# The second gate's weights in four 4 KB runs a partition and transfer, in place of one run of 16 KB

## The chip, the cores and the metric

The kernel runs on all 8 cores of one Trainium2 chip. Every core computes 64 of the 512 tokens with all weights, and no core waits for another. The metric is the device time of the slowest core in microseconds (us); lower is better. The kernel before takes 844.71 us (median of 3 runs, 844.60 to 844.96).

## The reference

One layer of a hybrid block over 512 tokens of width 2048, all in float32. `mod = silu(c) @ w_ada + b_ada` gives six vectors of 2048: shift, scale and gate for each of two sub-layers. The part that matters here is the second sub-layer:

```python
h2 = modulate(rms_norm(x, norm2_g), shift2, scale2)
# peer_ffn(h2):
q = (hf @ w_query).reshape(n_tok, PEER_HEADS, 2, PEER_HALF)
s = einsum('nhpd,hpkd->nhpk', q, sub_keys); sv, si = top_k(s, 16)
cand = sv[:, :, 0, :, None] + sv[:, :, 1, None, :]          # 256 pairs a head
top, pos = top_k(cand, 16); gate = softmax(top)
u = expert_down[idx]                                        # 8 heads x 16 rows of 2048 a token
act = gelu(einsum('td,thkd->thk', hb, u)) * gate
out = einsum('thk,thkd->td', act, expert_up[idx])
x = x + gate2 * out
```

`gate2` is one 2048 x 2048 product of the conditioning vector with a block of `w_ada`. It is needed only in the last line, after all experts.

## The kernel before

**The stream of weights.** All dense weights are laid out on the host as 194 tiles of 128 x 2048 numbers (1 MB), in the order in which TensorE uses them (`GROUPS`, `FIRST`, `END`). Two tiles are one transfer, called a pair here: 128 partitions x 4096 numbers, 16 KB in one run a partition, 2 MB in all. The SyncE queue issues 97 of them (`tiles`, L315 to L320) into a ring of six pair buffers (`slot_pair`, `RING = 12` tiles). A pair is issued when the tiles that held its buffer have been used (`tile_used`, which TensorE counts up after each tile in `product`, L387). The last 16 tiles, so the last eight pairs, are the second gate's: `gate2_0` (tiles 178 to 185, pairs G1 to G4) and `gate2_1` (186 to 193, G5 to G8).

**TensorE around the second gate.** It works in program order: the query products, tile 0 of `gate2_0`, transposes of the second half of the queries (L607), tiles 1 and 2, the second half's key scores (L617), tiles 3 and 4, the transposes that make `h2_rows` (L637, semaphore `h2r_done`), tiles 5 to 7, all of `gate2_1`, and only then the weighted sums over up rows (L648).

**The experts.** GpSimd issues 128 gathers in a fixed order (`GATHERS`): for each of 64 picks one of the row of `expert_down` (L356, "down") and one of the row of `expert_up` (L370, "up"), 128 rows of 8 KB each, one a partition. A row whose weight has vanished is given an index out of bounds and isn't moved. The order is downs 0 to 11, then by fours: ups 0 to 3, downs 12 to 15, ups 4 to 7, downs 16 to 19, and so on, the downs three groups ahead. VectorE multiplies each down row with `h2_rows` (L1044), ScalarE applies gelu, VectorE chooses the up rows of a group of four (L1031 to L1036, `ups_chosen`), and TensorE adds the up rows, weighted.

**Where the rows land.** Eleven buffers for downs: seven "homes", and the four ring slots of tiles 182 to 185. Eight for ups: the slots of tiles 186 to 193, that is of G5 to G8. So down 7 waits for the use of tile 182, up 0 for that of tile 186 and up 7 for that of tile 193; from up 8 on an up waits until TensorE has used the up eight before it (`ups_done`). GpSimd waits in order, so what stands behind a waiting gather waits too.

The order of GpSimd's issues around the change (`home_...` and `slot_pair_...` are the buffers, and the semaphores waited for stand in brackets):

```order
L356 DMA home_last<-down,expert 128x2048
L356 DMA home_h2t<-down,expert 128x2048 [waits h2r_done]
L356 DMA home_keys<-down,expert 128x2048 [waits sub_done]
L356 DMA home_query<-down,expert 128x2048
L356 DMA slot_pair_127<-down,expert 128x2048 [waits tile_used] x2
L356 DMA slot_pair_128<-down,expert 128x2048 [waits tile_used] x2
L356 DMA home_xr<-down,expert 128x2048 [waits dots_done]
L370 DMA slot_pair_129<-up,up_rows 128x2048 [waits tile_used,ups_chosen]
L370 DMA slot_pair_129<-up,up_rows 128x2048 [waits tile_used]
L370 DMA slot_pair_130<-up,up_rows 128x2048 [waits tile_used] x2
L356 DMA home_mod<-down,expert 128x2048 [waits dots_done]
```

The change leaves this order as it is; only when tiles are used can change.

Of the kernel before, what the change touches and what calls it, by code (L numbers as in the profile page):

```python
# [30 lines left out]
P = 128  # L31
# [22 lines left out]
TILE = 2048  # L54
# [7 lines left out]
FIRST, END, COUNT = {}, {}, dict(GROUPS)  # L62
# [4 lines left out]
N_TILES = _n  # L67
RING = 12


PER = 4
PICK_GROUPS = PICKS // PER
# [52 lines left out]
VEC_W = _n  # L125


def build(nc, stream, vec_in, gate_in, x_rows, pool_w, keys_t, down, up, out):
    ctx = ExitStack()
    with ctx:  # L130
        def sem(name):
            return ctx.enter_context(nc.semaphore(name))
# [4 lines left out]
        def at(name, shape, off, dt=F32):  # L137
            size = 4
            for n in shape[1:]:
                size *= n  # L140
            assert BASE + off + size <= LIMIT, (name, off, size)
            return nc.alloc_sbuf_tensor_at(name, shape, dt, offset=BASE + off)
# [4 lines left out]
        gate_rows = at("gate_rows", [2 * 4, 2 * BANK], o)  # L147
# [75 lines left out]
        slot_pair = [at(f"slot_pair{s}", [P, 2 * TILE], o + 16 * KB * s) for s in range(RING // 2)]  # L223
# [41 lines left out]
        pair_landed = [sem(f"pair_landed{s}") for s in range(RING // 2)]  # L265
# [46 lines left out]
        with nc.Block() as block:  # L312
            @block.sync
            def _(sp):
                def tiles(a, b):  # L315
                    for n in range(a, b, 2):
                        if n >= RING:
                            sp.wait_ge(tile_used, n - RING + 2)
                        sp.dma_start(slot_pair[n % RING // 2][:, :], stream[n // 2])\  # L319
                          .then_inc(pair_landed[n % RING // 2], 16)  # L320

                sp.dma_start(vec[:, :], vec_in).then_inc(vec_landed, 16)
                tiles(0, 2)
                sp.dma_start(xr[:, :], x_rows).then_inc(x_landed, 16)
                tiles(2, END["scale1_0"])
                sp.dma_start(pool_wt[:, :, :, :], pool_w).then_inc(pool_w_landed, 16)
                tiles(END["scale1_0"], END["wbp_1"])
                sp.dma_start(gate_rows[:, :], gate_in).then_inc(gate_landed, 16)
                tiles(END["wbp_1"], END["out_1"])
                sp.dma_start(keys[:, :, :], keys_t).then_inc(keys_landed, 16)  # L330
                tiles(END["out_1"], N_TILES)
                for n, (g, a, z) in enumerate(FINAL):
                    cols = slice(g * BANK + a, g * BANK + z)
                    sp.wait_ge(final_ready, n + 1)
                    sp.dma_start(out[:, cols], x1[:, cols]).then_inc(out_stored, 16)
                sp.wait_ge(out_stored, 16 * len(FINAL))
# [826 lines left out]
```

## Time and profile before

| | |
|---|---|
| median of 3 runs | 844.71 us |
| the profiled execution | 843.91 us |
| its span on the slowest core (6) | 842.1 us |
| spans of the eight cores | 833.9 to 842.1 us |
| TensorE matmul busy | 589.7 us (70%) |
| VectorE busy | 230.4 us (27%) |
| GpSimd busy | 127.8 us (15%) |
| DMA of this core | 275.18 MB, mean 327 GB/s |

The times are read from one profiled execution of core 6; times of single rows are us from its span's start. The span is 1.8 us short of the time of that execution, and that execution 0.8 us short of the median. The DMA share in a view of windows is the mean busy share of the core's 16 DMA engines; a "packet" is one contiguous piece that one of them moves. In the timeline of an engine the bracket at a row's end says how long the engine was idle just before it and what ended that.

### The profile page before, as it was taken

The numbers are of one execution on the slowest core, as the hardware profiler recorded it, in microseconds if no ns is written. First come the engines' busy times: TensorE is split into PE (matmuls) and PEld (weight loads), VectorE is DVE, ScalarE is ACT, GpSimd is POOL, SyncE is SP. The second block draws the span as 40 slices with busy tenths as digits, with TensorE's granted clock in tenths as the row PEclk, the third lists the DMA queues.
The fourth block names the chain that finished last, engine by engine and source line by source line (L and its number), as shares of the span: only waits on it lengthen the run. The fifth ranks groups of instructions, "written<-read, shape, count | busy, mean of one in ns | idle before, by whom it ended". The sixth has DMA issues, their size and how long they took to land.

```text
span 842.1 us, 5768 instructions; the slowest of 8 cores (833.9 to 842.1 us)
## 1 busy us (share of the span) xinstructions
PE 589.7 (70%) x2328; PEld 198.0 (24%) x2328; DVE 230.4 (27%) x409; ACT 61.9 (7%) x155; POOL 127.8 (15%) x132
## 2 busy tenths in 40 slices
PE   2766677897867667777656777768575764867866
PEld 0212232343412212122112222222221221212222
DVE  1000010121000000000010000117928967675986
ACT  0200010021000000000000000101000110101100
POOL 0000000000000000000000000001415766465631
PEclk9889799999997999979989998999977887777978
DMA  9999999999999999999999999999998999999972
GB/s 258 342 335 341 342 338 346 341 343 339 342 339 340 344 341 342 347 343 343 345 342 345 346 342 342 344 340 347 340 337 304 317 341 330 339 308 316 296 249 96
DMA packets 33450, 275.18 MB, mean 327 GB/s; under 512 B 11907, under 2 KB 12163, under 8 KB 12427
## 3 DMA queue, kind: packets, MB, share of 16 engines
q1 hardware_dynamic: 14992, 207.63, 72.3%
q0 software_dynamic: 18432, 67.19, 23.8%
q8 instruction: 18, 0.29, 0.1%
q14 instruction: 8, 0.07, 0.0%
HBM read 341.32 MB, written 0.52 MB: 406 GB/s over the span
## 4 chain that ended last, share of the span: by engine, by line
DMA 75%; PE 14%; issue 4%; DVE 4%; POOL 2%; SPq 0%; ACT 0%; POOLq 0%; DVEq 0%
DMA slot_pair<-stream 56%; DMA slot_pair<-up,up_rows 8%; PE bank L387 7%; DMA home_last<-down,expert 4%; PE bank L462 3%; DMA home_xr<-down,expert 3%; PE bank L648 3%; DMA slot_pair<-down,expert 2%; DMA home_keys<-down,expert 2%; POOL slot_pair L370 1%; DVE products_b L1044 1%; POOL slot_pair L356 0%; SPq L319 0%; PE h_rows L484 0%; DVE x L1069 0%
## 5 line engine op out<-in xcount | busy, mean ns | idle before, releaser
L387 PE MATMUL bank<-slot_pair,cond_rep 128*64 128x512 f32 x768 | 213.6, 706 | 108.4 <-DMA slot_pair<-stream 108.3
L648 PE MATMUL bank<-slot_pair,diag 128*64 128x512 f32 x480 | 133.8, 720 | 61.3 <-DMA slot_pair<-up,up_rows 61.3
L387 PE MATMUL bank<-slot_pair,h_t 128*64 128x512 f32 x448 | 113.2, 653 | 41.9 <-DMA slot_pair<-stream 40.8
L387 PEld LDWEIGHTS bank<-slot_pair,cond_rep 128*64 128x64 f32 x768 | 60.2, 160 | 254.7 <-issue 134.0
L356 POOL DMA_INDIRECT home_xr<-down,expert x6 | 6.1, 1012 | 585.3 <-DVE expert L1018 583.8
L648 PEld LDWEIGHTS bank<-slot_pair,diag 128*64 128x64 f32 x480 | 43.6, 165 | 151.2 <-issue 148.6
L370 POOL DMA_INDIRECT slot_pair<-up,up_rows x64 | 63.2, 988 | 87.3 <-PE bank L648 42.9
L387 PEld LDWEIGHTS bank<-slot_pair,h_t 128*64 128x64 f32 x448 | 33.8, 148 | 116.7 <-issue 68.4
L827 DVE TENSOR_TENSOR small<-h_rows,vec 128x8 f32<-128x8 f32 x8 | 1.0, 165 | 172.8 <-PE h_rows L406 172.8
L387 PE MATMUL bank<-slot_pair,m_t 128*64 128x512 f32 x128 | 32.3, 651 | 13.3 <-DMA slot_pair<-stream 12.5
L462 PE MATMUL bank<-slot_pair,h_t 128*128 128x512 f32 x64 | 27.7, 594 | 2.3 <-DMA slot_pair<-stream 2.3
L1044 DVE CUSTOM_DVE_ANT_0 products_a<-slot_pair,h_rows 128x2048 f32<-128x2048 f32 x11 | 25.2, 2286 | 9.6 <-DMA slot_pair<-down,expert 9.4
L920 DVE TENSOR_TENSOR gate<-gate,bank 128x512 f32<-128x512 f32 x2 | 1.4, 689 | 94.4 <-PE bank L387 94.4
L1044 DVE CUSTOM_DVE_ANT_0 products_b<-slot_pair,h_rows 128x2048 f32<-128x2048 f32 x11 | 25.1, 2284 | 1.3 <-DMA slot_pair<-down,expert 1.3
L356 POOL DMA_INDIRECT slot_pair<-down,expert x22 | 21.8, 990 | 9.0 <-issue 5.8
L387 PE MATMUL bank<-slot_pair,yp_t 128*64 128x512 f32 x64 | 16.3, 656 | 8.4 <-DMA slot_pair<-stream 8.4
L387 PE MATMUL bank<-slot_pair,y_t 128*64 128x512 f32 x64 | 16.1, 648 | 8.5 <-DMA slot_pair<-stream 8.5
L905 DVE TENSOR_TENSOR merged<-ga,bank 128x512 f32<-128x512 f32 x2 | 1.4, 687 | 70.1 <-PE bank L387 70.1
L786 ACT ACTIVATE gelus<-dots 128x4 f32<-128x4 f32 x16 | 3.3, 205 | 197.9 <-DVE dots L1044 197.9
L387 PEld LDWEIGHTS bank<-slot_pair,m_t 128*64 128x64 f32 x128 | 9.2, 148 | 35.7 <-DMA slot_pair<-stream 18.7
L792 ACT ACTIVATE diag<-vec,acts 128x64 f32<-128x64 f32 x64 | 17.0, 336 | 3.7 <-DVE acts L1031 3.7
L687 ACT ACTIVATE mod_row<-bank 128x512 f32<-128x512 f32 x8 | 4.8, 602 | 158.3 <-PE bank L387 158.3
(179 smaller groups left out, 354.0 us busy)
## 6 DMA issues: line engine op xcount, KB each, us to landing
slot_pair<-stream SPq DMA_DIRECT2D x97, 2048.0 KB, 33.4
xr<-x_rows SPq DMA_DIRECT2D x1, 1024.0 KB, 14.7
pool_wt<-pool_w SPq DMA_DIRECT2D x1, 1024.0 KB, 35.2
keys<-keys_t SPq DMA_DIRECT2D x1, 1024.0 KB, 35.5
slot_pair<-up,up_rows POOLq DMA_INDIRECT x64, 18.4
vec<-vec_in SPq DMA_DIRECT2D x1, 488.5 KB, 5.5
slot_pair<-down,expert POOLq DMA_INDIRECT x22, 22.6
out<-x SPq DMA_DIRECT2D x1, 256.0 KB, 2.3
```

Source lines behind the costliest of these rows:

```text
L356: pool.indirect_dma_start(down_row[s][:, :], None, down, bass.IndirectOffsetOnAxis(ap=expert[:, column(n):column(n) + 1], axis=0), bounds_ ...
L370: pool.indirect_dma_start(up_row[s][:, :], None, up, bass.IndirectOffsetOnAxis(ap=up_rows[:, n:n + 1], axis=0), bounds_check=N_EXPERTS - 1 ...
L387: mm = pe.matmul(bank[b][h * T:(h + 1) * T, :], lhs(cc), w[:, c, h, :], start=(cc == 0 and not opened), stop=(cc == 2 * count - 1))
L462: mm = pe.matmul(bank[2 + h][:, :], h_t[:, cc, :], w[:, c, h, :], start=(cc == 0), stop=(cc == C - 1))
L648: mm = pe.matmul(bank[g][h * T:(h + 1) * T, :], lhs, rows[:, h * BANK:(h + 1) * BANK], start=first, stop=last)
L687: act.activation(mod_row[k][:, g, :], bank[b0 + g][:, :], ACT.Copy).then_inc(rows_copied, 1)
L786: act.activation(gelus[:, PER * k:PER * (k + 1)], dots[:, PER * k:PER * (k + 1)], ACT.Gelu).then_inc(gelu_done, 1)
L792: act.activation(diag[k % DIAGS][:, n, :], v("token"), ACT.Identity, scale=acts[:, PER * k + n:PER * k + n + 1]).then_inc(diag_ready, 1)
L827: ins = dve.tensor_tensor(dst[:, 8 * g:8 * g + 8].rearrange("p (h n) -> p n h", h=2), blocks(b0 + g, 4)[:, :, 0:P:T], bias[:, 8 * g:8 * g ...
L905: dve.tensor_tensor(merged_g(g), ga[:, g, :], bank[g][:, :], ALU.mult).then_inc(wba_read, 1)
L920: dve.tensor_tensor(gate[:, g, :], gate[:, g, :], bank[2 + g][:, :], ALU.mult).then_inc(out_read, 1)
L1044: dve.tensor_tensor_reduce(products[n % 2][:, :], down_row[s][:, :], h2_rows[:, :], 1.0, 0.0, ALU.mult, ALU.add, accum_out=dots[:, n:n + 1 ...
```

## The change

The eight pairs of the second gate come from a tensor of their own, `late`, in which each pair is stored as four blocks of 128 partitions x 1024 numbers. The transfer of a pair reads, for each partition, four runs of 4 KB, which lie 512 KB apart in memory, and writes them side by side into the same 16 KB of the same buffer. Bytes, buffers, semaphores, waits and the order of all instructions stay. The 89 pairs before are as they were.

```diff
+LATE = FIRST["gate2_0"]
+QUARTER = TILE // 2
...
                     for n in range(a, b, 2):
                         if n >= RING:
                             sp.wait_ge(tile_used, n - RING + 2)
-                        sp.dma_start(slot_pair[n % RING // 2][:, :], stream[n // 2])\
-                          .then_inc(pair_landed[n % RING // 2], 16)
+                        if n < LATE:
+                            sp.dma_start(slot_pair[n % RING // 2][:, :], stream[n // 2])\
+                              .then_inc(pair_landed[n % RING // 2], 16)
+                        else:
+                            sp.dma_start(slot_pair[n % RING // 2].rearrange("p (q n) -> p q n", n=QUARTER),
+                                         late[(n - LATE) // 2].rearrange("q p n -> p q n"))\
+                              .then_inc(pair_landed[n % RING // 2], 16)
...
-    stream = np.ascontiguousarray(stream.reshape(N_TILES // 2, 2, P, TILE).transpose(0, 2, 1, 3)
-                                  .reshape(N_TILES // 2, P, 2 * TILE))
+    late = np.ascontiguousarray(stream[LATE:].reshape((N_TILES - LATE) // 2, 2, P, 2, QUARTER)
+                                .transpose(0, 1, 3, 2, 4).reshape(-1, 4, P, QUARTER))
+    stream = np.ascontiguousarray(stream[:LATE].reshape(LATE // 2, 2, P, TILE).transpose(0, 2, 1, 3)
+                                  .reshape(LATE // 2, P, 2 * TILE))
```

On the SyncE queue the end of the program now reads as follows (the last pair of the queries, the eight of the gate, the first store):

```order
L323 DMA slot_pair_130<-stream 128x4096
L326 DMA slot_pair_131<-late 128x4x1024
L326 DMA slot_pair_126<-late 128x4x1024
L326 DMA slot_pair_127<-late 128x4x1024
L326 DMA slot_pair_128<-late 128x4x1024
L326 DMA slot_pair_129<-late 128x4x1024
L326 DMA slot_pair_130<-late 128x4x1024
L326 DMA slot_pair_131<-late 128x4x1024
L326 DMA slot_pair_126<-late 128x4x1024
L343 DMA out<-x_58 128x512
```

Nothing has moved on this queue; eight issues have another shape.

## Rows read from the trace of the kernel before

**Rows 1.** The page: the chain that ended last, by engine.

```profile
DMA 75%; PE 14%; issue 4%; DVE 4%; POOL 2%; SPq 0%; ACT 0%; POOLq 0%; DVEq 0%
```

**Rows 2.** Five windows: busy time (instructions) by engine, TensorE clock, DMA share, GB/s.

```profile
500.00:570.00 70.00, 49.92 (x220) 17.36 (x218) 6.71 (x37) 6.17 (x13) 0.00 (x0) 0.93 1.00 342
584.00:640.00 56.00, 36.41 (x144) 11.86 (x146) 31.36 (x88) 3.38 (x8) 20.75 (x20) 0.85 0.99 339
640.00:660.00 20.00, 13.66 (x54) 4.67 (x52) 19.25 (x25) 2.54 (x10) 10.88 (x11) 0.83 0.85 291
660.00:810.00 150.00, 98.06 (x346) 31.33 (x344) 111.28 (x140) 15.84 (x61) 88.00 (x89) 0.78 0.96 320
810.00:842.00 32.00, 24.65 (x100) 8.38 (x96) 21.81 (x22) 1.63 (x7) 7.91 (x8) 0.87 0.40 132
```

**Rows 3.** The page: DMA queues (q1 is SyncE's, q0 GpSimd's): packets, MB, share.

```profile
q1 hardware_dynamic: 14992, 207.63, 72.3%
q0 software_dynamic: 18432, 67.19, 23.8%
```

**Rows 4.** Timeline of TensorE: start us, us, line, out<-in, count, idle before.

```profile
548.05 3.65 PE L387 MATMUL bank<-slot_pair,h_t 128*64 128x512 f32 x16 [2.00 <-DMA slot_pair<-stream]
...
573.12 5.35 PE L387 MATMUL bank<-slot_pair,h_t 128*64 128x512 f32 x16 [2.52 <-DMA slot_pair<-stream]
...
584.82 1.94 PE L387 MATMUL bank<-slot_pair,cond_rep 128*64 128x512 f32 x8 [0.84 <-DMA slot_pair<-stream]
...
592.23 1.94 PE L387 MATMUL bank<-slot_pair,cond_rep 128*64 128x512 f32 x8 [2.88 <-DMA slot_pair<-stream]
594.10 1.97 PE L637 MATMUL h_rows<-vec,h_t 128*128 128x128 f32 x16
...
635.88 5.16 PE L387 MATMUL bank<-slot_pair,cond_rep 128*64 128x512 f32 x16 [3.15 <-DMA slot_pair<-stream]
647.38 16.53 PE L648 MATMUL bank<-slot_pair,diag 128*64 128x512 f32 x64 [6.34 <-DMA slot_pair<-up,up_rows]
669.59 8.80 PE L648 MATMUL bank<-slot_pair,diag 128*64 128x512 f32 x32 [5.68 <-DMA slot_pair<-up,up_rows]
```

**Rows 5.** Timeline of VectorE: the dot products of the first five down rows.

```profile
605.68 2.29 DVE L1044 CUSTOM_DVE_ANT_0 products_a<-home_xr,h_rows 128x2048 f32<-128x2048 f32 x1
...
608.33 2.29 DVE L1044 CUSTOM_DVE_ANT_0 products_b<-home_mod,h_rows 128x2048 f32<-128x2048 f32 x1 [0.35 <-DMA home_mod<-down,expert]
...
624.68 2.29 DVE L1044 CUSTOM_DVE_ANT_0 products_b<-home_last,h_rows 128x2048 f32<-128x2048 f32 x1 [5.68 <-DMA home_last<-down,expert]
...
627.85 0.17 DVE L1036 CAST up_rows<-up_f 128x4 uint32<-128x4 f32 x1
633.54 2.29 DVE L1044 CUSTOM_DVE_ANT_0 products_a<-home_h2t,h_rows 128x2048 f32<-128x2048 f32 x1 [5.52 <-DMA home_h2t<-down,expert]
```

**Rows 6.** Timeline of GpSimd: issues of gathers.

```profile
584.25 1.13 POOL L356 DMA_INDIRECT home_xr<-down,expert  x1 [583.80 <-DVE expert L1018]
...
588.26 0.99 POOL L356 DMA_INDIRECT home_last<-down,expert  x1 [0.30 <-issue]
596.86 0.98 POOL L356 DMA_INDIRECT home_h2t<-down,expert  x1 [7.61 <-PE h_rows L637]
...
609.06 0.99 POOL L356 DMA_INDIRECT home_xr<-down,expert  x1 [0.30 <-issue]
628.81 0.98 POOL L370 DMA_INDIRECT slot_pair<-up,up_rows  x1 [18.76 <-DVE up_rows L1036]
...
645.94 0.99 POOL L370 DMA_INDIRECT slot_pair<-up,up_rows  x1 [7.09 <-DVE up_rows L1036]
...
656.29 0.99 POOL L370 DMA_INDIRECT slot_pair<-up,up_rows  x1 [0.30 <-issue]
```

**Rows 7.** DMA issues by line: transfers, KB each, median us from issue to landing.

```profile
vec<-vec_in SPq DMA_DIRECT2D x1, 488.5 KB, 5.5
```

**Rows 8.** Line 319 from 480 us on: ns min/median/max of one issue, first and last start.

```profile
L319 SPq DMA_DIRECT2D slot_pair<-stream x18: 327/328/328, 483.8 to 589.4; - x18
```

More of the change, by code:

```diff
@@ L125, with build @@
 VEC_W = _n
-def build(nc, stream, vec_in, gate_in, x_rows, pool_w, keys_t, down, up, out):
+def build(nc, stream, late, vec_in, gate_in, x_rows, pool_w, keys_t, down, up, out):
     ctx = ExitStack()
@@ L1146 @@
     down, up = np.ascontiguousarray(expert_down[0]), np.ascontiguousarray(expert_up[0])
-    shared = {"stream": stream, "gate_in": gate_rows, "pool_w": pool_w, "keys_t": keys_t, "down": down, "up": up}
+    shared = {"stream": stream, "late": late, "gate_in": gate_rows, "pool_w": pool_w, "keys_t": keys_t, "down": down, "up": up}
     rows = np.concatenate([np.zeros((T, D), f32), x[0]])
@@ L1155 @@
     args = [nc.dram_tensor(n, list(in_maps[0][n].shape), F32, kind="ExternalInput").ap()
-            for n in ("stream", "vec_in", "gate_in", "x_rows", "pool_w", "keys_t", "down", "up")]
+            for n in ("stream", "late", "vec_in", "gate_in", "x_rows", "pool_w", "keys_t", "down", "up")]
     out = nc.dram_tensor("out", [P, HALF], F32, kind="ExternalOutput").ap()
```

## Prediction

> **What bounds the kernel.** I read the chain of waits first: 75% of it is DMA [rows 1]. Then windows. While only weights stream the 16 engines are busy all the time at 342 GB/s; from 584 us, where the gathers start, to 640 us they are as busy, at 339 GB/s [rows 2]. Between 640 and 660 us the share is 0.85, the first hole (20 x 0.15 = 3.0 us); after it come 150 us of gathers at a share of 0.96 and 320 GB/s, and from 810 us on the chain of the last groups, where DMA no longer sets the pace [rows 2]. So nearly everything up to 810 us is bytes. The change moves no bytes, so it can move the end in two ways only: by the price of a byte, or by making the DMA engines run dry for longer or shorter than now.
>
> **How the engines divide themselves now.** The timelines of TensorE and VectorE tell it. Without gathers, pairs land every (573.12 - 548.05) / 4 = 6.27 us (five starts that each waited for a pair) [rows 4]. Beside gathers it is (635.88 - 592.23) / 5 = 8.73 us [rows 4]. The downs beside them, for which VectorE waits, land at 608.33 (the second) to 633.54 us (the fifth), so every 25.21 / 3 = 8.40 us [rows 5]. One gather lands for each pair, though a pair has 2 MB and a gather less than half of it: q0 moved 67.19 MB in 128 gathers, 0.525 MB each [rows 3]. What the two have alike is the number of pieces, 128 runs of a pair and 128 rows of a gather, kept or skipped. So each engine takes one piece of each queue in turn, whatever its size. A gather of this stage then costs 8.73 - 6.27 = 2.46 us of engine time.
>
> **Part 1: the share of the gathers.** A pair of the gate now has 512 pieces. Beside 128 rows of a gather go 128 of them, a quarter of a pair: 6.27 / 4 = 1.57 us. A gather in backlog lands every 2.46 + 1.57 = 4.03 us in place of 8.73, and the stream, while gathers are queued, takes 4.03 / 1.57 = 2.57 us for each us of its own work. Followed by steps:
>
> G2 lands at 584.82, G3 at 592.23, 7.41 us later and so 1.14 us over 6.27; the gathers (issued from 584.25 us) were thus beside its last 1.14 / 2.46 = 46%, 2.9 us of stream work, from 588.2 us on [rows 4, 6]. That part now takes 2.9 x 2.57 = 7.5 us: G3 lands at 595.7. Behind it on TensorE stand tile 4 (1.94 us) and the transposes (1.97 us), so `h2_rows` is ready at 599.6 instead of 596.1 [rows 4]. GpSimd issues down 4 then, 3.5 us late. VectorE doesn't notice: it chooses the second half's experts until the first dot at 605.68 [rows 5], 6 us of cover. The last scores before that choice need tile 3 of G2, which has landed by then.
>
> Downs 0 to 3 land by 588.2 + 4 x 4.03 = 604.3; the dots run from 605.7 without a wait, 4 x 2.29 us, and the ups of group 0 are chosen at about 616 instead of 628.0 [rows 5]. This is the gain, 12 us, and it isn't usable: up 0 needs the slot of tile 186, in G5. Stream work left at 588.2 is 2.9 + 5 x 6.27 = 34.3 us. With gathers queued all the time G4 lands at 588.2 + 9.2 x 2.57 = 612, G5 at 588.2 + 15.4 x 2.57 = 628, its tiles are used by 633 (two tiles take up to 5.35 us [rows 4]); ups 0 and 1 go out at 631 to 633. All 12 downs have landed by 588.2 + 12 x 4.03 = 636.6, and 15.5 us of stream work are left. Beside that come ups 0 to 5, at the mean price 0.525 MB / 342 GB/s = 1.5 us, so 9 us, and about 2 us of downs 12 to 15: the last pair lands at about 663 instead of 635.9, its tiles are used by 668, and TensorE starts the weighted sums at about 668 instead of 647.4 [rows 4].
>
> **Part 2: what runs dry.** Until 663 the engines have the stream. Then ups 6 and 7 wait for the tiles of G8 (about 666 and 668 us), downs 16 to 19 stand behind them in GpSimd's order, each issue 0.99 + 0.30 = 1.29 us after the one before [rows 6], and up 8 waits until TensorE has used up 0 (16.53 / 8 = 2.07 us [rows 4]). From an issue to its first rows some 2 to 4 us pass (584.25 to 588.2 above). So between 663 and 670 us almost nothing is queued. I put the dry time at 8 us, and 3 us more for patches before it, when G8 is the only transfer left and engines finish it unevenly. The hole of 3.0 us at 640 to 660 us goes, since its cause was ups 4 to 7 waiting for their choice until 645.94 [rows 6]. Net 8 + 3 - 3 = 8 us.
>
> Bounds: if no engine ever ran dry, -3.0 us. If the end followed TensorE's later start whole, +20.6 us, less the 5.68 us wait between ups 7 and 8 that goes because eight ups have landed by then [rows 4]: +15 us. I take +8, since from 660 us on the share of 0.96 says that bytes and not the ring of ups set most of the pace [rows 2].
>
> **Part 3: the price of a byte in 4 KB pieces.** Not in the trace as such. Nearest below: rows of 8 KB run at 320 / 0.96 = 333 GB/s [rows 2], 2.6% under 342; on the eight pairs' 50 us that is 1.3 us. The other neighbour is `vec`, 3.9 KB a partition, 488.5 KB in 5.5 us [rows 7]; that is 89 GB/s with issue, completion and the first pair's share in it, and taken as it stands it would make the gate's 16.8 MB 139 us longer, far outside what the 8 KB rows say; it stays the far end and weighs little. Nothing excludes a gain of the same size. I take 0, since between 342 and 333 GB/s the bytes count more than the pieces, and keep 1.3 us both ways. SyncE's issues, 0.33 us each now [rows 8], may take four times that; up to six pairs stand issued ahead of the one that is needed, which hides it.
>
> **The rivals.** (a) *The turn keeps its 16 KB*: shares stay, 844.7 us. For it: nothing here shows that the unit is a run and not bytes up to 16 KB. Against it: gathers with 8 KB rows and skipped rows keep one turn each [rows 3, 5]. The Trainium skill, "DMA: Bandwidth & Descriptors", section "Queues, rings and completion order", says that an engine goes round its queues by packets, and that a packet typically holds some 9 to 17 descriptors. By that rule four 4 KB runs would share one turn and the time would not change; the trace shows turns of one run at 16 KB, and can't say so for 4 KB.
> (b) *The early downs pay*: the choice of group 0 comes 12 us early, and the stream ends early enough (before about 650 us) for ups 4 to 7 to be queued when it does. Then only the hole at 640 to 660 us goes: 844.7 - 3 = 842, faster. It decides if the gathers take clearly less than one turn in two, or POOL's waits let fewer than eight extra gathers in front of G8.
> (c) *The pieces are slow*: the four runs of a partition lie 512 KB apart. If all engines ask the same part of memory at once, the pairs take longer. A fifth more on 50 us is 10 us of DMA work, all on the path, beside the 8: 863 us. Against it: gathers of scattered rows run at 333 GB/s here [rows 2].
> [...]
>
> **The numbers.** The profiled execution took 843.91 us and its span 842.1; I count from the median, 844.7, and the shift holds for both. Forecast 844.7 + 8 = 852.7 us, chance 0.60, own range 847 to 860. (a) 0.13, (b) 0.15, (c) 0.12. The range reaches to (b) below, 841.5, and above over the +15 bound and (c): 866. A measurement of this kernel tells 0.2% (1.7 us) from no change. Slower: nearly all of the forecast and (c), 0.68; no change: (a) and the edges, 0.15; faster: (b) and a little, 0.17.
>
> **What would show it.** Right: downs 1 to 4 land about 4 us apart; `h2_rows` transposes near 598; the last wait for a gate pair ends near 663; weighted sums start near 668; the DMA share falls below 0.5 for some us near 665 and is 1.0 before 650; up 8 is issued at 670 to 675, where it was at 656.29 [rows 6]. Wrong: pairs still 8.7 us apart beside gathers (a); sums starting before 655 us (b); pairs over 6.5 us apart before the gathers start, near 580 us (c).

## Result: 857.3 us, 1.5% slower

The changed kernel takes 857.28 us (median of 6 runs, 855.52 to 858.28) against 844.69 us; the ratio is 1.0148 [1.0135, 1.0161], so 12.6 us more. The forecast was 852.7 us. The page of the profile after, its span, the slices and the queues:

```profile
span 856.0 us, 5768 instructions; the slowest of 8 cores (840.1 to 856.0 us)
DMA  8999999999999999999999999999996999999963
GB/s 275 332 325 337 342 341 345 338 343 334 346 340 340 346 341 343 345 341 343 340 346 339 343 341 345 340 332 327 331 320 207 293 339 316 337 321 319 327 228 105
q1 hardware_dynamic: 18064, 207.63, 71.5%
q0 software_dynamic: 18432, 67.92, 23.9%
```

SyncE's queue moved the same 207.63 MB as in [rows 3], in 18064 - 14992 = 3072 more pieces: 8 pairs x 384. So the change does what it says. A hole has appeared in slice 31 (642 to 663 us): DMA share 0.6 to 0.7, 207 GB/s. The rows that follow are of core 5, the slowest.

The gate's pairs and the weighted sums in TensorE's timeline (start, us, line, count, idle before), for [rows 4]:

```profile
587.40 2.33 PE L395 MATMUL bank<-slot_pair,cond_rep 128*64 128x512 f32 x8 [0.87 <-DMA slot_pair<-late]
...
596.59 2.99 PE L395 MATMUL bank<-slot_pair,cond_rep 128*64 128x512 f32 x8 [3.72 <-DMA slot_pair<-late]
599.51 2.81 PE L645 MATMUL h_rows<-vec,h_t 128*128 128x128 f32 x16
...
612.08 4.99 PE L395 MATMUL bank<-slot_pair,cond_rep 128*64 128x512 f32 x16 [7.89 <-DMA slot_pair<-late]
...
625.73 4.99 PE L395 MATMUL bank<-slot_pair,cond_rep 128*64 128x512 f32 x16 [7.67 <-DMA slot_pair<-late]
641.49 5.64 PE L395 MATMUL bank<-slot_pair,cond_rep 128*64 128x512 f32 x16 [10.77 <-DMA slot_pair<-late]
649.09 3.65 PE L395 MATMUL bank<-slot_pair,cond_rep 128*64 128x512 f32 x16 [1.96 <-DMA slot_pair<-late]
656.31 5.06 PE L395 MATMUL bank<-slot_pair,cond_rep 128*64 128x512 f32 x16 [3.57 <-DMA slot_pair<-late]
661.20 13.90 PE L656 MATMUL bank<-slot_pair,diag 128*64 128x512 f32 x64
```

While downs are queued G3 to G6 land (641.49 - 596.59) / 3 = 15.0 us apart, against 8.73 before (13.4 to 14.9 us on cores 1, 3 and 7, whose waits show every one of these pairs). The last pair lands at 656.3 instead of 635.9 us, and the sums start at 661.2 instead of 647.4.

GpSimd's issues of ups 0, 2 and 6, for [rows 6]:

```profile
629.88 0.99 POOL L378 DMA_INDIRECT slot_pair<-up,up_rows  x1 [9.76 <-PE bank L395]
...
645.98 0.99 POOL L378 DMA_INDIRECT slot_pair<-up,up_rows  x1 [13.46 <-PE bank L395]
...
660.46 0.98 POOL L378 DMA_INDIRECT slot_pair<-up,up_rows  x1 [3.98 <-PE bank L395]
```

All three waited for TensorE to use tiles of the gate, in turn those of G5, G6 and G8. From 632.5 to 646.0 us GpSimd issued nothing, because up 2 needs a buffer of G6. Before, the ups waited for their choice [rows 6].

The gathers from issue to landing, median us, before (issued at 584.25, 585.68, 586.97 and 588.26 us):

```profile
home_xr<-down,expert POOLq DMA_INDIRECT x1, 16.0
home_mod<-down,expert POOLq DMA_INDIRECT x1, 22.6
home_xn<-down,expert POOLq DMA_INDIRECT x1, 29.7
home_last<-down,expert POOLq DMA_INDIRECT x1, 36.4
```

and after (issued at 587.38, 588.78, 590.04 and 591.30 us on this core):

```profile
home_xr<-down,expert POOLq DMA_INDIRECT x1, 10.8
home_mod<-down,expert POOLq DMA_INDIRECT x1, 15.1
home_xn<-down,expert POOLq DMA_INDIRECT x1, 17.3
home_last<-down,expert POOLq DMA_INDIRECT x1, 18.7
```

Issue plus landing time: 600.2, 608.3, 616.7 and 624.7 us before, 8.2 us apart; 598.2, 603.9, 607.3 and 610.0 us after, 3.9 us apart (4.03 forecast). The gathers have got the larger share that the turns call for.

And where DMA ran dry, in windows of the slowest core after (busy by engine, clock, DMA share, GB/s), for [rows 2]:

```profile
584.00:640.00 56.00, 26.58 (x111) 9.39 (x108) 43.70 (x113) 5.24 (x14) 14.17 (x14) 0.76 0.98 330
640.00:660.00 20.00, 12.98 (x44) 3.81 (x46) 6.18 (x9) 1.27 (x5) 7.91 (x8) 0.78 0.64 224
660.00:680.00 20.00, 15.10 (x72) 4.69 (x68) 15.74 (x19) 2.23 (x7) 15.03 (x16) 0.99 0.85 257
680.00:700.00 20.00, 14.00 (x42) 4.51 (x44) 11.39 (x18) 2.54 (x10) 14.66 (x15) 0.67 1.00 331
...
642.00:644.00 2.00, 2.00 (x6) 0.47 (x4) 2.00 (x1) 0.00 (x0) 0.00 (x0) 0.50 0.21 86
644.00:646.00 2.00, 2.00 (x8) 0.61 (x6) 0.91 (x6) 1.27 (x5) 0.03 (x1) 0.62 0.12 49
```

Dry time (a window's length times what its DMA share lacks to 1) from 584 to 700 us: 1.1 + 7.2 + 3.0 = 11.3 us, where before had 0.6 + 3.0 and, over 660 to 700, hardly any. Between 642 and 646 us the share is 0.12 to 0.21: two or three of 16 engines still work, though G7 and G8 haven't landed (649.1 and 656.3). So the others must be done with both (SyncE's last issue ended at 620.3 us, so both were queued), and from GpSimd nothing has come since 632.5 us. All eight cores have such a hole between 640 and 660 us, 5.0 to 8.2 us long in sum. The window of 584 to 700 us on all eight cores, before (cores 1 and 6, the highest and the lowest share):

```profile
584.00:700.00 116.00, 68.86 (x246) 21.85 (x244) 80.81 (x149) 10.09 (x34) 54.49 (x55) 0.81 1.00 342
584.00:700.00 116.00, 72.72 (x278) 23.71 (x278) 82.95 (x150) 10.69 (x35) 59.33 (x59) 0.83 0.96 328
```

and after (cores 0 and 1, the lowest and the highest):

```profile
584.00:700.00 116.00, 73.08 (x230) 22.21 (x228) 75.03 (x143) 10.69 (x35) 46.27 (x47) 0.69 0.87 284
584.00:700.00 116.00, 75.35 (x244) 22.71 (x244) 78.25 (x146) 10.63 (x35) 48.50 (x49) 0.70 0.95 322
```

The mean of the eight is 0.978 before and 0.914 after, so 2.6 and 10.0 us of dry time: 7.4 us more. In these two executions the mean of the eight spans rose from 838.5 to 847.9 us, by 9.4, the largest by 13.9. What is over 7.4 us is looked for below.

### The profile page after: what moved, and what is told of

The parts are those of the page before. It is cut to its first block, busy times and chain, and to the rows that moved or that the text cites. A ratio compares the mean times of both kernels' runs of the same rounds, so it can differ in the third digit from the quotient of the medians.

```text
span 856.0 us, 5768 instructions; the slowest of 8 cores (840.1 to 856.0 us)
## 1 busy us (share of the span) xinstructions
PE 594.3 (69%) x2328; PEld 200.1 (23%) x2328; DVE 230.3 (27%) x409; ACT 62.0 (7%) x155; POOL 127.1 (15%) x132
## 3 DMA queue, kind: packets, MB, share of 16 engines
q1 hardware_dynamic: 18064, 207.63, 71.5%
## 4 chain that ended last, share of the span: by engine, by line
DMA 77%; PE 17%; issue 3%; POOL 1%; DVE 1%; SPq 0%; ACT 0%; POOLq 0%; DVEq 0%
DMA slot_pair<-stream 54%; DMA slot_pair<-up,up_rows 11%; DMA slot_pair<-late 10%; PE bank L395 9%; PE bank L656 5%; PE bank L470 3%; DMA home_keys<-down,expert 2%; POOL slot_pair L378 1%; DVE products_b L1052 0%; SPq L323 0%; POOL slot_pair L364 0%; PE h_rows L492 0%; DVE x L1077 0%; DVE gate L1076 0%; PE h_rows L414 0%
## 5 line engine op out<-in xcount | busy, mean ns | idle before, releaser
L395 PE MATMUL bank<-slot_pair,cond_rep 128*64 128x512 f32 x768 | 221.2, 728 | 122.4 <-DMA slot_pair<-stream 85.1
L656 PE MATMUL bank<-slot_pair,diag 128*64 128x512 f32 x480 | 125.9, 684 | 62.9 <-DMA slot_pair<-up,up_rows 62.9
L395 PE MATMUL bank<-slot_pair,h_t 128*64 128x512 f32 x448 | 115.6, 667 | 35.2 <-DMA slot_pair<-stream 34.0
```

The source lines that it names most:

```text
L395: mm = pe.matmul(bank[b][h * T:(h + 1) * T, :], lhs(cc), w[:, c, h, :], start=(cc == 0 and not opened), stop=(cc == 2 * count - 1))
L656: mm = pe.matmul(bank[g][h * T:(h + 1) * T, :], lhs, rows[:, h * BANK:(h + 1) * BANK], start=first, stop=last)
```

## The experiments

The experiments ran on four chips, each with runs of before beside them, and ratios are to those: 851.5 us for the first four, 855.6 for the two halves and the two in which no row is skipped, 841.5 for the eight runs and the first two that hold downs back, 843.6 for the last. All use one frame, in which `PIECES` runs a partition are given to the pairs named in `IN_PIECES`, and the other pairs stay whole:

```diff
+PIECES = 4
+IN_PIECES = [m for m in range(N_TILES // 2) if m >= FIRST["gate2_0"] // 2]
+WHOLE = [m for m in range(N_TILES // 2) if m not in IN_PIECES]
...
-                        if n < LATE:
-                            sp.dma_start(slot_pair[n % RING // 2][:, :], stream[n // 2])\
+                        if n // 2 in WHOLE:
+                            sp.dma_start(slot_pair[n % RING // 2][:, :], stream[WHOLE.index(n // 2)])\
```

My theory: turns by pieces let the gathers pass the stream, the ups' buffers wait behind it, and the engines run dry. The rivals: the pieces themselves cost time; or their distance in memory does.

**One run from the second tensor** (`PIECES = 1`).

> The gate's eight pairs come from the tensor of their own, but in one run of 16 KB a partition. Share theory (the engines take one piece of each queue in turn, so 512 pieces a pair in place of 128 give the gathers four times the share): the time of before, 844.7 us, within 0.2%. Rival: if the second tensor itself or its place in memory costs something, up to the 857.3 us of after.

Measured: 0.9991 [0.9975, 1.0006]. The second tensor costs nothing measurable.

**Two runs of 8 KB** (`PIECES = 2`).

> The gate's pairs in two runs of 8 KB, 256 pieces a pair. Share theory: a down lands every 2.46 + 6.27/2 = 5.6 us beside the stream (8.4 to 8.7 before, about 4 after); downs 0 to 3 land by about 611, the ups of group 0 are chosen by 616, G5 is used by about 621, so ups 0 to 3 go out without a hole and the last pair lands near 649; TensorE starts the weighted sums near 655, and the engines run dry hardly more than before. Time 842 to 847, not a third of the way to 857.3. Price theory (each further piece costs time): 128 more pieces a pair in place of 384, a third of 12.6 us, so 848.9 us.

Measured: 1.0022 [1.0003, 1.0042], 1.9 us on 844.7. That is 846.6, inside what the share theory said and under the 848.9 of the price theory. A third of the extra pieces brings about a seventh of the loss. Pairs G3 and G6:

```profile
596.56 3.26 PE L397 MATMUL bank<-slot_pair,cond_rep 128*64 128x512 f32 x8 [3.47 <-DMA slot_pair<-late]
...
628.74 5.95 PE L397 MATMUL bank<-slot_pair,cond_rep 128*64 128x512 f32 x16 [4.83 <-DMA slot_pair<-late]
```

They are (628.74 - 596.56) / 3 = 10.7 us apart; two gathers to a pair make 6.27 + 2 x 2.46 = 11.2. The last pair landed at 650.5 us and the weighted sums started at 655.6, 649 and 655 expected. So sums that start 8 us later than before cost at most those 1.9 us as long as the engines stay busy: over the eight cores they were dry for 3.6 us from 584 to 700 us, for 2.6 before.

**Four runs close together.**

```diff
-                                         late[IN_PIECES.index(n // 2)].rearrange("q p n -> p q n"))\
+                                         late[IN_PIECES.index(n // 2)][:, :, 0:PIECE])\
```

> Four runs of 4 KB a partition as in after, but the four lie 4.25 KB apart in memory (256 B of padding between them) in place of 512 KB. Share theory: as after, 857.3 us within 3 us, downs 1 to 4 still about 4 us apart. Rival (the pieces are slow because they lie 512 KB apart): the time falls by what that costs, to 853 or below.

Measured: 1.0134 [1.0113, 1.0156], next to the 1.0148 of the change. The distance of 512 KB isn't the cause. The Trainium skill, "DMA: Bandwidth & Descriptors", section "Latency and other measured facts", gives 207 GB/s for copies between tensors in memory whose partitions lie 512 KB apart, where it has 214 as the full rate. In the change neighbouring partitions lie 4 KB apart and only the four runs of one partition 512 KB, so no run here shows that pitch.

**All pairs but the gate's in four runs** (`IN_PIECES` = the 89 before `gate2_0`).

> All 89 pairs ahead of the second gate come in four runs of 4 KB, the gate's eight in one run of 16 KB. No gathers run beside those 89. Share theory: no loss but the price of a 4 KB byte; the windows of 570 to 584 us in after show 331 GB/s where 342 stood, 3%, which on 89 pairs x 6.27 us = 558 us would be up to 17 us; at no price 844.7 us. So 845 to 862. Price theory (the 12.6 us of after are all the price of pieces, 1.6 us a pair): 845 + 89 x 1.6 = 985 us.

Measured: 1.0165 [1.0146, 1.0184], 14.0 us for 89 pairs, 0.16 us a pair. The stream without gathers, with 16 KB (the one-run kernel) and then with 4 KB, 300 to 500 us:

```profile
300.00:500.00 200.00, 148.18 (x524) 43.32 (x526) 8.20 (x12) 6.13 (x10) 0.00 (x0) 0.81 1.00 340
```

```profile
300.00:500.00 200.00, 147.93 (x522) 42.93 (x522) 8.20 (x12) 6.12 (x10) 0.00 (x0) 0.80 0.99 331
```

331 for 340 GB/s, 2.7%, with the engines as busy. The first gather goes out at 589.7 us with 16 KB and at 603.3 with 4 KB (means over the cores), 13.5 us later: the loss is nearly all in the stream. As an estimate from this price, the gate's eight pairs cost 8 x 0.16 = 1.3 us by themselves, a tenth of the 12.6.

**Only G1 to G4 in four runs.**

```diff
+IN_PIECES = [m for m in range(N_TILES // 2) if FIRST["gate2_0"] <= 2 * m < END["gate2_0"]]
```

> Only G1 to G4 (gate2_0) come in four runs of 4 KB; G5 to G8, whose buffers the ups use next, in one run of 16 KB. Share theory with the buffers as its price: the downs rush ahead as in after (G3 at 596, G4 at 612), but then a pair lands for each gather again, 8.7 us each, so G8 lands by 647 and the weighted sums start near 652 instead of 661; nothing runs dry for long. Ratio to before 0.998 to 1.004. Rival (every pair in pieces costs the same, wherever it is): half of the 1.48%, 1.0074.

Measured: 1.0015 [0.9997, 1.0032].

**Only G5 to G8 in four runs** (`gate2_1` in that line).

> Only G5 to G8 (gate2_1) come in four runs of 4 KB. Share theory: G1 to G4 land as in before (G4 at 602), then the stream gives way to downs and ups until its end near 658, as late as in after, since the bytes ahead of it are the same; ups 2 to 7 wait for their buffers. Ratio 1.010 to 1.015. Rival (the same cost a pair): 1.0074.

Measured: 1.0114 [1.0077, 1.0152]. The same number of pieces costs nothing measurable in one half and nearly the whole in the other. First half in pieces, the last pair, and DMA at 640 to 660 us:

```profile
639.74 3.65 PE L397 MATMUL bank<-slot_pair,cond_rep 128*64 128x512 f32 x16 [0.84 <-DMA slot_pair<-stream]
640.00:660.00 20.00, 12.88 (x48) 3.88 (x44) 16.98 (x23) 2.54 (x10) 11.12 (x12) 0.83 0.99 330
```

Second half in pieces:

```profile
660.64 6.55 PE L397 MATMUL bank<-slot_pair,cond_rep 128*64 128x512 f32 x16 [5.57 <-DMA slot_pair<-late]
640.00:660.00 20.00, 9.18 (x30) 2.42 (x26) 9.85 (x12) 1.27 (x5) 7.91 (x8) 0.84 0.85 284
660.00:680.00 20.00, 19.36 (x78) 6.18 (x80) 11.95 (x14) 2.23 (x7) 10.26 (x11) 0.84 0.59 170
```

With the second half whole, G8 lands at 639.7 us and nothing runs dry; with it in pieces, G8 lands at 660.6 and 3.0 + 8.2 us are dry. Over the eight cores the dry time from 584 to 700 us is 1.9 us for the first half and 10.3 for the second. What makes a pair in pieces dear is that buffers of ups stand behind it. The waits for tiles in GpSimd's timeline say the same; a run in which the ups have buffers of their own wasn't made.

**Eight runs of 2 KB** (`PIECES = 8`).

> The gate's pairs in eight runs of 2 KB, 1024 pieces a pair. Share theory: all twelve downs have landed before the buffers of the ups open in after already, so a still larger share of the gathers adds little; what is added is the price of pieces, which the run with 89 pairs in 4 KB puts at 14 us / 89 = 0.16 us a pair for 384 more pieces, so 0.37 us for 896, 3 us in place of 1.3. Ratio to before 1.016 to 1.022. Price theory (loss in proportion to pieces): 1.48% x 896 / 384 = 3.5%, 1.035.

Measured: 1.0213 [1.0161, 1.0266]. A further 512 pieces a pair add 0.65%, far under the 2% of the price theory. Over the eight cores the dry time is 10.0 us, as in the change: a still larger share brings no more of it, presumably since all downs pass already.

**No row skipped, one run and four runs.** In both, the index that skips a row of vanished weight isn't set:

```diff
-                    step(dve.tensor_scalar(no_row[:, :, :], pick_weight[:, four, :], 0.0, float(N_EXPERTS),
+                    step(dve.tensor_scalar(no_row[:, :, :], pick_weight[:, four, :], 0.0, 0.0,
...
-                    step(dve.tensor_scalar(no_up[:, :], acts[:, cols], 0.0, float(N_EXPERTS), ALU.is_equal, ALU.mult))
+                    step(dve.tensor_scalar(no_up[:, :], acts[:, cols], 0.0, 0.0, ALU.is_equal, ALU.mult))
```

> Gate in one run of 16 KB, and no row of a gather is skipped: rows of vanished weight are fetched too (their weight stays 0), 1.05 MB a gather and the same on every DMA engine. It is the reference for the next run. 134 MB of gathers in place of 67, so about 67 MB / 0.333 = 200 us longer, 1035 to 1055 us.

> As the run before, but the gate in four runs of 4 KB. If the dry time ahead of the last pair (640 to 650 us in after, share 0.36) comes from engines that were dealt more kept rows than others, it goes here, as all have the same; left are the price of pieces (1.3 us) and the wait for the ups' buffers after G8: 4 to 9 us over the run before. If engines lag for another reason, or the late start of the sums sets the end, 12 us or more over it.

Measured: 1038.1 and 1042.4 us, 4.3 us apart, inside the 4 to 9. With four runs of each and intervals of some 3 us on both, that alone says little; but over the eight cores the dry time from 584 to 700 us is 1.2 us in the one and 5.5 in the other, 4.3 us more too. The four-run kernel's pairs G5 and G8, and two windows:

```profile
637.59 5.14 PE L397 MATMUL bank<-slot_pair,cond_rep 128*64 128x512 f32 x16 [11.11 <-DMA slot_pair<-late]
...
690.54 5.97 PE L397 MATMUL bank<-slot_pair,cond_rep 128*64 128x512 f32 x16 [11.62 <-DMA slot_pair<-late]
640.00:680.00 40.00, 15.79 (x44) 4.07 (x40) 12.81 (x18) 2.54 (x10) 9.16 (x10) 0.65 0.99 330
680.00:700.00 20.00, 9.46 (x34) 3.00 (x36) 10.09 (x12) 0.20 (x1) 3.79 (x5) 0.66 0.64 230
```

Pairs are (690.54 - 637.59) / 3 = 17.7 us apart. By turns it should be 6.27 + 4 gathers x 1.05 MB / 342 GB/s = 18.5: four gathers to a pair, counted with gathers of known size. And there is no hole until G8 has come; the dry time (7.2 us) lies behind it. So in the change the dry time ahead of the last pair seems to belong to engines that were dealt more kept rows than others, and whose runs of a pair stay behind with them. These two kernels differ in their number of bytes from the change, so I call that supported, not shown.

**Downs held back.** GpSimd holds downs 5 to 11 until the tiles of G7 have been used:

```diff
+                        if n == 5:
+                            pool.wait_ge(tile_used, FIRST["gate2_1"] + 6)
```

> Four runs of 4 KB as in after, but GpSimd holds downs 5 to 11 back until the tiles of G7 have been used, so that only downs 0 to 4 can pass the stream. Nothing else moves. If the loss comes from gathers that the turns let pass the stream while the ups' buffers wait behind it, it goes: downs 0 to 4 early, the stream's end at 588.2 + 34.3 + 5 x 2.46 = 635 us as in before, weighted sums from about 648; left is the price of pieces, 1.3 us: ratio 1.000 to 1.004. If the loss lies in the pieces or in the stalls of SyncE's issues: 1.010 or more.

> The control of the run before: the same hold of downs 5 to 11, the gate in one run of 16 KB. In before these downs land only after 636 us anyway, so 0.998 to 1.003; a larger change would be the price of the hold itself, to be taken off the run before.

Measured: 1.0128 [1.0101, 1.0155] with four runs, 1.0088 [1.0059, 1.0117] with one. Both expectations missed. The first lies where its rival put it, the pieces or SyncE's slow issues, but the one-run kernel, which has neither, rose too: the hold has a price of its own; 620 to 630 us with four runs, then with one:

```profile
620.00:630.00 10.00, 7.98 (x32) 2.37 (x30) 0.00 (x0) 0.00 (x0) 0.80 (x1) 0.83 0.28 113
```

```profile
620.00:630.00 10.00, 8.84 (x32) 2.52 (x32) 3.72 (x8) 1.27 (x5) 2.82 (x3) 0.83 0.27 100
```

The stream was through before the held downs came, 7 us dry in each. Of the comparison between the two something is left: with seven of the twelve downs kept from passing, four runs cost 0.40% over one run (3.4 us, each ratio +-0.3%) in place of 1.48%.

**Held for less** (`+ 4`, the tiles of G6).

> As the run that held downs 5 to 11 until G7 was used (1.0128; both it and its control ran dry at 620 to 630 us, share 0.28, because the stream was through before the held downs came), but they are let go two tiles earlier, when the tiles of G6 have been used. By the turns: G6 lands at 588.2 + 21.7 + 5 x 2.46 = 622, used 627; 5 us of stream work are left and take 14 us beside the downs, so G8 lands near 643 and nothing runs dry. If the loss of after comes from gathers passing the stream: 1.000 to 1.005. If it comes from the pieces themselves or from the slow issues of SyncE: 1.010 or more.

Measured: 1.0082 [1.0052, 1.0112]: between the two answers, missed again. Its windows:

```profile
620.00:630.00 10.00, 7.72 (x30) 2.11 (x28) 2.91 (x6) 1.14 (x5) 0.00 (x0) 0.83 0.61 237
630.00:640.00 10.00, 6.86 (x32) 1.89 (x28) 2.30 (x2) 0.00 (x0) 7.53 (x8) 1.00 0.70 211
```

3.9 + 3.0 = 6.9 us are dry again on this core, the slowest; over the eight cores it is 3.6 us from 584 to 700. G8 had been expected to land at 643 us and landed at 634.5. I had counted when the mean engine is through with G8; most are earlier, and landing, by which the hold is let go, goes by the last. No release that leaves no hole was found, and dry time alone doesn't account for the 0.8%, so the hold gives the direction only.

No kernel beat the one before. The nearest that changes what runs beside what, G1 to G4 in pieces, has 1.9 us of dry time in place of 2.6 (mean share 0.984 over 584 to 700 us) and the same time.

## Why the prediction was right, and where it was off

The sign and the mechanism held, the size was short by a third: +8 us forecast, +12.6 measured, inside its own range of 847 to 860.

- **One piece of each queue in turn**: held. Downs 3.9 us apart for 4.03, pairs 15.0 us apart for 6.27 x 2.57 = 16.1, which holds for gathers queued without a break.
- **`h2_rows` late, but covered**: held. The transposes end at 602.3 us, the first dot starts at 608.7, right behind the choice of experts, in a kernel whose gathers began 3 us later on its slowest core.
- **The choice of group 0 comes early and can't be used**: held; the first up was issued at 629.88 us, after a wait of 9.76 us for TensorE's use of G5, not for its choice. (Before it was 628.81, and waited for the choice [rows 6].)
- **End of the stream**: G8 at 656.3 for 663 us, sums at 661.2 for 668, up 8 issued at 668.5 for 670 to 675. Downs and ups beside the tail were fewer than I put there: ups 2 and 3 went out only at 646 and 648 us, held up by G6.
- **Dry time**: the sum was right on the slowest core, 11.3 us for 8 + 3, its place wrong: some 7 us fall before the last pair lands and some 3 us after, the reverse of my split. The share was to be 1.0 before 650 us and was 0.12 to 0.21 at 642 to 646. I had named the uneven engines and sized them at 3 us, and had let ups 2 to 5 follow at once, where up 2 waited 13.5 us for G6. Over all cores dry time rose by 7.4 us, for a forecast of 8.
- **Price of 4 KB pieces**: taken as 0 with 1.3 us kept as the bound; the run with 89 pairs puts it at an estimated 1.3 us. This term was mis-sized, at the end of its bounds.
- **What is left**: 7.4 + 1.3 = 8.7 us of the 12.6, so some 4 us have no term. In the two profiled executions the mean span rose by 9.4 us and the largest by 13.9, and dry time went from 0 to 4.6 us by core to 6 to 15, which looks as if the uneven deal spread the cores and the metric took the worst. More executions give that little room. Over the eight recorded of the change the mean span is 850.1 us, and the slowest core is 5.6 us above it; in before it is 3.6 us above in the one profiled execution and 4.3 to 5.1 on the four chips of the experiments. With the four runs close together the mean span rose by 11.9 us and the slowest core by 12.6, on one chip. So the spread is worth some 1 to 2 us, and the rest of the gap stays open.

The rivals: (a), the turn keeps 16 KB, falls with the downs 3.9 us apart. The Trainium skill, "DMA: Bandwidth & Descriptors", section "Queues, rings and completion order", has packets of typically 9 to 17 descriptors as the unit of a turn. If descriptors are runs, the traces disagree: to a pair came 1 gather at 16 KB, (10.7 - 6.27) / 2.46 = 1.8 at 8 KB and (15.0 - 6.27) / 2.46 = 3.5 at 4 KB, near the 1, 2 and 4 of one run a turn, and the traces decide. (b), the early downs pay, needed G8 before 650 us, and had it only where G5 to G8 stayed whole: 1.0015, no gain either. (c), slow pieces, is right for 1.3 us and wrong in its reason; G1 and G2, before the gathers, landed 587.4 - 581.3 = 6.1 us apart, not over 6.5.

## What to carry to other kernels

The two queues here share the DMA engines by pieces, so the size of a piece acts as a priority: cutting the stream in four let 3.5 gathers, near four, go beside a pair in place of one. Before using that, ask what the favoured transfers wait for next: if their next buffers are freed by the stream that now gives way, the lead is worth nothing, and the engines run dry towards the stream's end. Cut, if at all, only the pairs that free no such buffer; here even that gained nothing.

## What the runs showed of the hardware that I had not expected

SyncE's issues got slow out of proportion, before (0.33 us, [rows 8]) and after, and where 89 pairs come in pieces (ns min/median/max):

```profile
L326 SPq DMA_DIRECT2D slot_pair<-late x8: 379/7388/14472, 548.2 to 606.5; - x8
```

```profile
L328 SPq DMA_DIRECT2D slot_pair<-late x72: 368/5802/12382, 96.5 to 556.1; - x72
```

I had allowed four times 0.33 us. The first two of the eight took 0.38 us, the third, at 561 us, 10.2: as if there were room for a fixed number of pieces and an issue waited for room. Why wasn't tested. It cost nothing that can be seen: with 89 pairs in pieces the engines stayed 0.99 busy. A pair landed 29.8 us (median) after its issue began, 24 us after the issue ended, which is three to four pairs of stream.

The few engines that lag don't catch up fast: with most of the others idle, G7 landed 7.6 us after G6 (641.49 to 649.09), more than the 6.27 us in which all 16 move a pair.

TensorE's granted clock played no visible part: after the change cores 0 to 3 had 0.807 and cores 4 to 7 0.876, at median spans of 849.0 and 848.0 us:

```profile
die 0 (median of its cores): 849.0 us, clock 0.807
die 1 (median of its cores): 848.0 us, clock 0.876
```
